# Output projection from high and low parts, w_out between the halves of gate 1, and gate 1 shared by GpSimd and ScalarE

## The chip, the cores and the metric

One Trainium2 chip, 8 cores. The sequence of 1,024 tokens is cut into 8 blocks of 128; each core computes one block from its own tokens and the 128 before them, with all weights loaded by itself, and the cores exchange nothing. The metric is the device time in microseconds of the slowest core. TensorE multiplies, VectorE, ScalarE and GpSimd work elementwise, SyncE (SP) issues the loads.

## The reference

One layer of a decoder with two head groups, in float32, `D_MODEL` = 1024, `D_FF` = 2816. What matters here:

```python
mod = (silu(c) @ w_ada + b_ada)
sh1, sc1, g1, sh2, sc2, g2 = split(mod, 6)
h = rmsnorm(x, g_norm1) * (1 + sc1) + sh1
q, k, v, gate_b, gate_c, xc = split(h @ w_in)
attn = banded_sink_attention(q, k, v, sinks, rel_bias)
conv = gate_b * causal_short_conv(gate_c * xc, conv_w)
merged = concatenate([rmsnorm(attn, g_attn_out), rmsnorm(conv, g_conv_out)])
x = x + g1 * (merged @ w_out)
h2 = rmsnorm(x, g_norm2) * (1 + sc2) + sh2
gate, up = split(h2 @ w_gu)
x = x + g2 * ((silu(gate) * up) @ w_down)
return rmsnorm(x, g_final)
```

`w_out` is 1024 x 1024. The gate g1 is a vector of 1024 numbers, each the dot product of silu(c) with a column of `w_ada`.

## The kernel before

**Loads.** All weights come through a ring of six slots of 2 MB (2048 KB in the profile) each, in the order written in `ORDER` (L72): four chunks `mod` for the first modulation with `kv` and `q` among them, three `conv`, `("gate", 0)` and `("gate", 1)` (the two halves of g1), `("wo", 0)` and `("wo", 1)` (the two column halves of `w_out`), three more `mod`, the first `gu`, the last `mod`, the rest of `gu`, then `w_down`. Chunk n lies in slot n modulo 6, so SP waits in `wait_slot` until chunk n - 6 has been used (for `conv` by the tile counts of `conv_done`, for `gate` and `mod` by the dots, for `wo` by `out_done`). `PARTS` says in how many transfers a chunk is loaded: four of 512 KB for `gate` and `mod`, one for `wo`. SP works strictly in this order.

**The modulation.** A block of a `mod` or `gate` chunk is 128x1024: 128 columns of `w_ada`, turned. VectorE multiplies it by silu(c) (`condb`) and sums along the row in one instruction (`dot`, L599; `dot_gate`, L617, which writes `raw` and counts `gate_dotted`). `finish_gate` (L625) adds the bias, TensorE spreads the column over the partitions (`spread_gate`, L850, into the banks `B_G1`), and ScalarE copies it into `row` (`make_gate`, L378).

**The stage around the change** (about 57 to 112 us). TensorE: scores, then the convolution's projection in four tiles (`conv_tile`, L916), with the turning of the probabilities and `pv` in between; the sums of squares of both groups (L956, L962); then `project` (L970), fp32 matmuls of `mT` (the merged activations, 8 tiles of 128x128) with the weights as they lie in the ring, two column halves of 8 products each; every fp32 product stands in the profile as two matmuls. VectorE: `gated_conv(i)` in six small steps with drains between them (L669 to L680), the two group norms and `merge_attn` (L706), `merge_conv` (L712), the dots, and `x1` (L732, L734) per half. ScalarE: `copy_c` (L428), which takes the first third of a conv tile out of PSUM, squares (`square_conv`, L439; L455), roots (`root_group`, L458). VectorE's order was, written out by hand: four `dot_gate(0, b)`, `finish_gate(0)`, `gated_conv(2)`, `merge_attn`, `gated_conv(3)`, `dot_gate(1, 0)`, `dot_gate(1, 1)`, `merge_conv`, `dot_gate(1, 2)`, `dot_gate(1, 3)`, `finish_gate(1)`, `make_pair(1, 0)`, first half of `x1`, `make_pair(1, 1)`, second half of `x1`. `x1` waits for `gate_made` and `out_done`.

**The FFN** already multiplies from parts: for a piece of weights ScalarE makes the high part (`high`, L498, a copy to fp32r), VectorE the low part (`low`, L753, weight minus high part), and TensorE forms three products, high x high and low activation x high weight (L993) and high activation x low weight (L999). It begins after the second norm, around 120 us. GpSimd has only the masks of the bias at 30 to 33 us and two products at the very end (L341, L343).

## Time and profile before

| | |
|---|---|
| time, 2 runs | 251.58 and 251.62 us, median 251.6 |
| the profiled execution's own time | 249.88 us |
| its span, slowest core (core 4) | 248.1 us |
| spans of the 8 cores | 246.1 to 248.1 us |
| TensorE busy | 210.7 us, 85% of the span |
| VectorE busy | 176.5 us, 71% |
| ScalarE busy | 119.5 us, 48% |
| GpSimd busy | 9.3 us, 4% |
| loaded | 74.54 MB, mean 303 GB/s |
| chain that ended last | TensorE 61%, VectorE 11%, DMA 10%, ScalarE 7% |

The span runs from the first to the last instruction of one profiled execution; all times below count from its start. A share of busy time is a mean over stages that differ. The chain is followed back from the last instruction to what released each step, and says where a saving could show. In a timeline, the bracket at the end of a row is the idle time before it and what ended it.

### The profile page before, as it was taken

To read this page: it belongs to the slowest core of one execution; us is meant where nothing else is said; L and a number is where in the kernel's file an instruction comes from. 1 tells how busy PE (TensorE), PEld (TensorE's weight loads), DVE (VectorE), ACT (ScalarE), POOL (GpSimd) and SP (SyncE) were. 2 spreads that over 40 slices of the span, in tenths; PEclk is the share of its full clock that TensorE was granted. 3 is DMA by queue.
4 is the path that set the end of the run, shared out by engine and by line. 5 is a ranking of instruction groups with operands and counts; after the bars stand their busy time and mean duration, and the time that the engine had idled before them with its cause. 6 is when DMAs were issued, how large, how long until landed. Compare 5 with 4: busy or idle time off the path is not lost.

```text
span 248.1 us, 2822 instructions; the slowest of 8 cores (246.1 to 248.1 us)
## 1 busy us (share of the span) xinstructions
PE 210.7 (85%) x953; PEld 166.7 (67%) x953; DVE 176.5 (71%) x305; ACT 119.5 (48%) x193; POOL 9.3 (4%) x13
## 2 busy tenths in 40 slices
PE   5099789889999969993648999999999997799980
PEld 1085679879997954442427888888888885488750
DVE  0199805426186479988999788888888969999543
ACT  2832320246841020015829866677776563475623
POOL 2000030000000000000000000000000000003500
PEclk9995559888888877886565888888888889998886
DMA  6999999999999999999999999999999999995002
GB/s 178 264 329 333 334 351 361 331 336 316 349 327 320 313 338 347 335 341 339 346 361 336 341 309 357 322 337 333 340 351 334 340 344 343 319 304 188 0 0 86
DMA packets 14466, 75.24 MB, mean 303 GB/s; under 512 B 1746, under 2 KB 1778, under 8 KB 11764
## 3 DMA queue, kind: packets, MB, share of 16 engines
q1 hardware_dynamic: 14256, 74.77, 90.1%
q10 hardware_dynamic: 196, 0.30, 0.4%
q8 instruction: 7, 0.11, 0.2%
q14 instruction: 7, 0.06, 0.1%
HBM read 74.54 MB, written 0.52 MB: 303 GB/s over the span
## 4 chain that ended last, share of the span: by engine, by line
PE 61%; DVE 11%; DMA 10%; ACT 7%; issue 4%; DVEq 2%; POOL 2%; ACTq 1%; SPq 1%
PE ps L993 20%; PE ps L916 10%; PE ps L999 10%; DMA ring<-w_mod 9%; PE ps L970 7%; DVE wlo L753 3%; ACT whi L498 3%; DVE ring L617 2%; DVE ring L599 2%; POOL x L341 2%; PE ps L942 2%; PE ps L842 2%; PE ps L856 1%; PE ps L860 1%; PE ps L1007 1%
## 5 line engine op out<-in xcount | busy, mean ns | idle before, releaser
L753 DVE TENSOR_TENSOR wlo<-ring,whi 128x1024 fp32r<-128x1024 f32 (+1 forms) x67 | 78.4, 1202 | 13.9 <-PE ps L999 10.3
L498 ACT ACTIVATE whi<-ring 128x1024 fp32r<-128x1024 f32 (+1 forms) x67 | 66.1, 1036 | 7.5 <-PE ps L999 7.5
L993 PE MATMUL ps<-whi,h 128*128 128x512 f32 x176 | 55.9, 457 | 7.0 <-ACT whi L498 4.1
L993 PEld LDWEIGHTS ps<-whi,h 128*128 128x128 f32 x176 | 39.2, 229 | 16.0 <-DVE h L746 8.6
L599 DVE SCALAR_TENSOR_TENSOR ring<-ring,condb 128x1024 f32<-128x1024 f32 x32 | 37.6, 1221 | 10.6 <-DMA ring<-w_mod 10.5
L999 PE MATMUL ps<-wlo,h 128*128 128x512 f32 x88 | 29.8, 446 | 0.0
L916 PEld LDWEIGHTS ps<-hT,ring 128*128 128x128 f32 x192 | 26.1, 223 | 1.1 <-issue 1.0
L916 PE MATMUL ps<-hT,ring 128*128 128x130 f32 (+1 forms) x192 | 26.4, 308 | 0.0
L993 PE MATMUL ps<-whi,act 128*128 128x512 f32 x86 | 25.4, 417 | 0.1
L999 PEld LDWEIGHTS ps<-wlo,h 128*128 128x128 f32 x88 | 19.9, 226 | 4.2
L993 PEld LDWEIGHTS ps<-whi,act 128*128 128x128 f32 x86 | 16.9, 202 | 3.9 <-ACT whi L498 0.6
L617 DVE SCALAR_TENSOR_TENSOR ring<-ring,condb 128x1024 f32<-128x1024 f32 x16 | 19.1, 1219 | 0.0
L970 PE MATMUL ps<-ring,mT 128*128 128x512 f32 x32 | 18.1, 731 | 0.0
L999 PE MATMUL ps<-wlo,act 128*128 128x512 f32 x43 | 14.6, 420 | 1.7 <-DVE wlo L753 1.7
L970 PEld LDWEIGHTS ps<-ring,mT 128*128 128x128 f32 x32 | 7.4, 237 | 9.1 <-issue 9.1
L378 ACT ACTIVATE row<-ps 128x512 f32<-128x512 f32 x4 | 2.4, 597 | 22.6 <-PE ps L850 22.6
L341 POOL TENSOR_TENSOR x<-x 128x512 f32<-128x512 f32 x1 | 4.5, 4454 | 194.1 <-DVE x L810 194.1
L999 PEld LDWEIGHTS ps<-wlo,act 128*128 128x128 f32 x43 | 8.4, 203 | 4.9 <-DVE wlo L753 3.4
L389 ACT ACTIVATE hT<-xT,mod 128x256 f32<-128x256 f32 x8 | 4.2, 591 | 13.5 <-DVE mod L610 13.4
L506 ACT ACTIVATE hid<-ps 128x256 f32<-128x256 f32 x11 | 4.2, 385 | 12.8 <-PE ps L999 12.8
L884 PE MATMUL ps<-hT,ring 128*128 128x256 f32 x16 | 6.5, 499 | 3.5 <-issue 2.7
L856 PE MATMUL ps<-ident,xn 128*128 128x128 f32 x16 | 3.4, 404 | 6.7 <-DVE xn L593 6.7
(125 smaller groups left out, 212.3 us busy)
## 6 DMA issues: line engine op xcount, KB each, us to landing
ring<-w_mod SPq DMA_DIRECT2D x32, 512.0 KB, 14.1
ring<-w_gu SPq DMA_DIRECT2D x7, 2048.0 KB, 26.2
ring<-w_down SPq DMA_DIRECT2D x20, 512.0 KB, 18.2
ring<-w_gate SPq DMA_DIRECT2D x16, 512.0 KB, 18.6
ring<-w_conv SPq DMA_DIRECT2D x3, 2048.0 KB, 33.3
ring<-w_gu SPq DMA_DIRECT2D x6, 1024.0 KB, 24.3
ring<-w_out SPq DMA_DIRECT2D x2, 2048.0 KB, 24.3
ring<-w_q SPq DMA_DIRECT2D x1, 2048.0 KB, 25.4
```

What stands on the lines that cost most here:

```text
L341: pool.tensor_tensor(x2g[:, c_], x2g[:, c_], x1[:, c_], ALU.add).then_inc(S["x2_begun"], 1)
L498: a.activation(whi[:, p % HIGHS, 0:tiles, :].rearrange("p k n -> p (k n)"), slot(chunk)[:, first * HALF:(first + tiles) * HALF], ACT.Copy) ...
L599: v.scalar_tensor_tensor(w, w, 1.0, condb[:], ALU.mult, ALU.mult, accum_out=raw[:, i, b:b + 1]).then_inc(S["mod_dotted"], 1)
L617: v.scalar_tensor_tensor(w, w, 1.0, condb[:], ALU.mult, ALU.mult, accum_out=raw[:, 2 * PAIRS + j, b:b + 1]).then_inc(S["gate_dotted"], 1)
L753: v.tensor_tensor(wlo[:, p % LOWS, 0:tiles, :].rearrange("p k n -> p (k n)"), slot(chunk)[:, first * HALF:(first + tiles) * HALF], whi[:, ...
L842: ins = pe.matmul(ps[:, B_COND + b, :], ones[0:1, :], condb[0:1, b * HALF:(b + 1) * HALF], start=True, stop=True)
L856: ins = pe.transpose(ps[:, 2 * t + k // 4, (k % 4) * P:(k % 4 + 1) * P], xn[:, t, k * P:(k + 1) * P], ident[:])
L884: pe.matmul(ps[:, B_KV, 0:TOK], kv[:, 0, k, :], hT[:, k, :], start=k == 0, **ends)
L916: ins = pe.matmul(ps[:, B_CONV[i % 2], m * TC:m * TC + width], w[:, tile % 4, k, :], hT[:, k, TOK - width:TOK], start=k == 0, stop=k == KC ...
L970: ins = pe.matmul(ps[:, B_WO[half], :], mT[:, m, :], w[:, m, :], start=m == 0, stop=m == KC - 1)
L993: pe.matmul(ps[:, bank, :], lhs[:, m, first_tile + q, :], whi[:, p % HIGHS, q, :], start=start and q == 0 and m == 0, stop=False)
L999: ins = pe.matmul(ps[:, bank, :], lhs[:, 0, first_tile + q, :], wlo[:, p % LOWS, q, :], start=False, stop=stop and q == tiles - 1)
```

## The change

It does five things together.

- The output projection: each half of `w_out` is split into four parts of two tiles. ScalarE copies each part to fp32r (`high_wo`), VectorE subtracts (`low_wo`); the merged activations `mT` are split likewise (`high_m`, `low_m`, two halves of 128x512). TensorE forms 3 fp32r products in place of one fp32 product, in the order first half of the rows for both column halves, then the second.
- `ORDER`: both chunks of `w_out` now lie between gate 1's halves, `("gate", 0), ("wo", 0), ("wo", 1), ("gate", 1)`, and are loaded in four parts each. A slot of `w_out` comes free with its lows, one of the first two gate halves with the sums.
- Gate 1's dots leave VectorE: GpSimd multiplies each block by `condb` in place, ScalarE sums it by a copy with an accumulator (`sum_gate`). The text of the kernel calls the halves of g1 gate 0 and gate 1.
- `finish_gate(1)` moves behind `make_pair(1, 0)` and waits for the sums. The spreading of gate 0 moves behind the first two quarters of the projection.
- Buffers: `hT`, `sq` and `norm` move so that the new parts find room (the low parts of `w_out` use `h2`'s and other free space), `x1T` goes, its square writes PSUM, and `y` has one buffer, not two.

```diff
--- before.py
+++ after.py
@@ -70,7 +70,7 @@
 MOD_BLOCKS = 4
 
 ORDER = [("mod", 0), ("mod", 1), ("mod", 2), ("kv",), ("q",), ("mod", 3)]
-ORDER += [("conv", 0), ("conv", 1), ("conv", 2), ("gate", 0), ("gate", 1), ("wo", 0), ("wo", 1)]
+ORDER += [("conv", 0), ("conv", 1), ("conv", 2), ("gate", 0), ("wo", 0), ("wo", 1), ("gate", 1)]
...
 for _chunk, _parts in (*((("mod", i), MOD_BLOCKS) for i in range(2 * PAIRS)), *((("gate", j), MOD_BLOCKS) for j in range(len(GATES))),
-                       (("gu", 0), 4), (("gu", 1), 2), (("gu", FG - 2), 2), (("gu", FG - 1), 2)):
+                       (("wo", 0), 4), (("wo", 1), 4), (("gu", 0), 4), (("gu", 1), 2), (("gu", FG - 2), 2), (("gu", FG - 1), 2)):
     PARTS[AT[_chunk]] = _parts
...
-            hT = sb("hT", [P, KC, TOK], F32, fa)
...
+            hT = sb("hT", [P, KC, TOK], F32, fa)
+            sq = sb("sq", [P, KC, P], F32, fa)
+            norm = sb("norm", [P, 2, 4, P], F32, fa)
...
             u = sb("u", [P, 2, TC], F32, fa)
-            y = sb("y", [P, 2, P], F32, fa)
+            y = sb("y", [P, P], F32, fa)
             conv = sb("conv", [P, CC, P], F32, fa)
-            sq = sb("sq", [P, KC, P], F32, fa)
             mT = sb("mT", [P, KC, P], F32, fa)
-            x1T = sb("x1T", [P, KC, P], F32, fa)
-            norm = sb("norm", [P, 2, 4, P], F32, fa)
+            wo_lo_own = sb("wo_lo_own", [P, 3, PT, HALF], F32R, fa)
+
+        with ExitStack() as fw:
+            wo_hi = sb("wo_hi", [P, 2 * PG, PT, HALF], F32R, fw)
+            wo_lo_qh = sb("wo_lo_qh", [P, 3, PT, HALF], F32R, fw)
+            m2 = sb("m2", [P, 2, KC, P], F32R, fw)
 
...
                     elif kind == "wo":
-                        sp.wait_ge(S["out_done"], which[0] + 1)
+                        sp.wait_ge(S["wo_lo"], PG * (which[0] + 1))
                     elif kind == "mod":
 
                         sp.wait_ge(S["mod_dotted"], MOD_BLOCKS * (which[0] + 1))
+                    elif which[0] < 2:
+                        sp.wait_ge(S["gate_summed"], MOD_BLOCKS * (which[0] + 1))
                     else:
-                        sp.wait_ge(S["gate_dotted"], MOD_BLOCKS * (which[0] + 1))
+                        sp.wait_ge(S["gate_dotted"], MOD_BLOCKS * (which[0] - 1))
...
+            pool.wait_ge(S["condb_made"], 1)
+            for j in range(2):
+                for b in range(MOD_BLOCKS):
+                    chunk = AT["gate", j]
+                    wait_loaded(pool, chunk, b)
+                    w = slot(chunk)[:, b * D:(b + 1) * D]
+                    pool.tensor_tensor(w, w, condb[:], ALU.mult).then_inc(S["gate_times"], 1)
...
+            def sum_gate(j, b):
+
+                a.wait_ge(S["gate_times"], MOD_BLOCKS * j + b + 1)
+                w = slot(AT["gate", j])[:, b * D:(b + 1) * D]
+                a.activation(w, w, ACT.Copy, accum_out=raw[:, 2 * PAIRS + j, b:b + 1]).then_inc(S["gate_summed"], 1)
+
+            def high_wo(p):
+
+                chunk, part = C_WO[p // PG], p % PG
+                wait_loaded(a, chunk, part)
+                a.activation(flat(wo_hi[:, p]), slot(chunk)[:, part * PT * HALF:(part + 1) * PT * HALF], ACT.Copy).then_inc(S["wo_hi"], 1)
+
+            def high_m(n):
+                a.wait_ge(S[("m_attn_made", "m_conv_made")[n]], 1)
+                a.activation(flat(m2[:, 0, 4 * n:4 * n + 4, :]), flat(mT[:, 4 * n:4 * n + 4, :]), ACT.Copy).then_inc(S["m_hi"], 1)
...
@@ -450,7 +484,14 @@
             copy_pT(0)
             copy_pT(1)
             square_conv(1)
+            sum_gate(0, 0)
+            sum_gate(0, 1)
+            high_wo(0)
+            high_wo(1)
             copy_c(2)
+            sum_gate(0, 2)
+            high_wo(2)
+            high_wo(3)
             a.wait_ge(S["pv_done"], 2)
             a.activation(sq[:, 0:AC, :].rearrange("p j n -> p (j n)"), ps[:, B_ATTN, :], ACT.Square).then_inc(S["attn_squared"], 1)
             def root_group(n):
@@ -459,9 +500,18 @@
 
             square_conv(2)
             root_group(0)
+            sum_gate(0, 3)
+            high_wo(4)
             copy_c(3)
+            high_m(0)
             square_conv(3)
+            high_wo(5)
             root_group(1)
+            high_wo(6)
+            high_wo(7)
+            high_m(1)
+            for b in range(MOD_BLOCKS):
+                sum_gate(1, b)
 
             make_gate(0, 0, B_G1[0])
             make_gate(0, 1, B_G1[1])
@@ -469,7 +519,7 @@
 
             for half in range(2):
                 a.wait_ge(S["x1_made"], half + 1)
-                a.activation(x1T[:, 4 * half:4 * half + 4, :].rearrange("p k n -> p (k n)"), x1[:, half * HALF:(half + 1) * HALF], ACT.Square,
+                a.activation(ps[:, B_G1[half], :], x1[:, half * HALF:(half + 1) * HALF], ACT.Square,
...
+                if sub == 0:
+                    v.wait_ge(S["gate_summed"], MOD_BLOCKS * (j + 1))
...
-                bank, uu, yy = ps[:, B_CONV[i % 2], :], u[:, i % 2, :], y[:, i % 2, :]
+                bank, uu, yy = ps[:, B_CONV[i % 2], :], u[:, i % 2, :], y[:]
...
-            for b in range(MOD_BLOCKS):
-                dot_gate(0, b)
+            def low_wo(p):
+
+                chunk, part = C_WO[p // PG], p % PG
+                v.wait_ge(S["wo_hi"], p + 1)
+                v.tensor_tensor(wo_lo[p], slot(chunk)[:, part * PT * HALF:(part + 1) * PT * HALF].rearrange("p (k n) -> p k n", n=HALF),
+                                wo_hi[:, p], ALU.subtract).then_inc(S["wo_lo"], 1)
+
+            def low_m(n):
+                v.wait_ge(S["m_hi"], n + 1)
+                k = slice(4 * n, 4 * n + 4)
+                v.tensor_tensor(m2[:, 1, k, :], mT[:, k, :], m2[:, 0, k, :], ALU.subtract).then_inc(S["m_lo"], 1)
+
+            low_wo(0)
+            low_wo(1)
+            gated_conv(2)
+            low_wo(2)
+            low_wo(3)
+            merge_attn()
             finish_gate(0)
-            gated_conv(2)
-            merge_attn()
+            low_wo(4)
             gated_conv(3)
-            dot_gate(1, 0)
-            dot_gate(1, 1)
+            low_m(0)
+            low_wo(5)
             merge_conv()
-            dot_gate(1, 2)
-            dot_gate(1, 3)
+            low_wo(6)
+            low_m(1)
+            low_wo(7)
+            make_pair(1, 0)
             finish_gate(1)
-            make_pair(1, 0)
             for half in range(2):
...
             conv_tile(3, 1, 3)
-            spread_gate(0, B_G1[0])
             pe.wait_ge(S["conv_squared"], CC)
             for i in range(CC):
                 ins = pe.matmul(ps[:, B_RMS[1], 0:P], ones[:], sq[:, AC + i, :], start=i == 0, stop=i == CC - 1)
             ins.then_inc(S["conv_summed"], 1)
 
-            def project(half, first, last):
-
-                wait_loaded(pe, C_WO[half])
-                w = slot(C_WO[half]).rearrange("p (k n) -> p k n", k=KC)
-                for m in range(first, last):
-                    ins = pe.matmul(ps[:, B_WO[half], :], mT[:, m, :], w[:, m, :], start=m == 0, stop=m == KC - 1)
+            def project(half, n):
+
+                for p in range(half * PG + 2 * n, half * PG + 2 * n + 2):
+                    pe.wait_ge(S["wo_hi"], p + 1)
+                    for q in range(PT):
+                        k = PT * (p % PG) + q
+                        for m in range(2):
+                            if m == 1 and q == 0:
+                                pe.wait_ge(S["m_lo"], n + 1)
+                            pe.matmul(ps[:, B_WO[half], :], m2[:, m, k, :], wo_hi[:, p, q, :], start=k == 0 and m == 0, stop=False)
+                    pe.wait_ge(S["wo_lo"], p + 1)
+                    for q in range(PT):
+                        k = PT * (p % PG) + q
+                        ins = pe.matmul(ps[:, B_WO[half], :], m2[:, 0, k, :], wo_lo[p][:, q, :], start=False, stop=k == KC - 1)
                 return ins
 
-            pe.wait_ge(S["m_attn_made"], 1)
-            project(0, 0, AC)
-            pe.wait_ge(S["m_conv_made"], 1)
-            project(0, AC, KC).then_inc(S["out_done"], 1)
-            project(1, 0, AC)
+            pe.wait_ge(S["m_hi"], 1)
+            project(0, 0)
+            project(1, 0)
+            spread_gate(0, B_G1[0])
+            pe.wait_ge(S["m_hi"], 2)
+            project(0, 1).then_inc(S["out_done"], 1)
             spread_gate(1, B_G1[1])
-            project(1, AC, KC).then_inc(S["out_done"], 1)
+            project(1, 1).then_inc(S["out_done"], 1)
...
-        "w_out": np.stack([tiles(out_rows[:, h * HALF:(h + 1) * HALF]).reshape(P, -1) for h in range(2)]),
+        "w_out": np.stack([in_parts(tiles(out_rows[:, h * HALF:(h + 1) * HALF]), "wo", h) for h in range(2)]),
```

## Rows read from the trace of the kernel before

**Rows 1.** The page: GB/s that the DMA engines moved, 40 slices of 6.2 us

```profile
GB/s 178 264 329 333 334 351 361 331 336 316 349 327 320 313 338 347 335 341 339 346 361 336 341 309 357 322 337 333 340 351 334 340 344 343 319 304 188 0 0 86
```

**Rows 2.** Chain that ended last: start us, length us, engine, line, instructions

```profile
71.20 6.41 PE ps L916 x48
...
82.23 1.06 PE ps L956 x8
...
92.21 13.54 PE ps L970 x24
105.75 1.06 PE ps L850 x8
106.82 4.22 PE ps L970 x8
111.13 0.69 DVE x L732
...
141.60 2.10 PE ps L993 x8
...
233.36 1.34 PE ps L993 x4
```

**Rows 3.** VectorE's timeline: start us, length us, line, operation, tiles, idle before

```profile
67.47 0.29 DVE L669 TENSOR_TENSOR u<-ps,gate_c 128x130 f32<-128x130 f32 x1 [4.66 <-ACT gate_c L428]
...
69.39 0.29 DVE L680 TENSOR_TENSOR conv<-ps,y 128x128 f32<-128x128 f32 x1
...
83.74 0.35 DVE L692 TENSOR_SCALAR norm<-ps,mean 128x128 f32<-128x128 f32 x1 [3.58 <-ACT norm L458]
...
87.91 0.29 DVE L669 TENSOR_TENSOR u<-ps,gate_c 128x130 f32<-128x130 f32 x1 [0.66 <-ACT gate_c L428]
...
92.65 0.35 DVE L692 TENSOR_SCALAR norm<-ps,mean 128x128 f32<-128x128 f32 x1 [0.27 <-ACT norm L458]
...
98.65 1.22 DVE L599 SCALAR_TENSOR_TENSOR ring<-ring,condb 128x1024 f32<-128x1024 f32 x1
...
111.13 0.69 DVE L732 TENSOR_TENSOR x<-ps,row 128x512 f32<-128x512 f32 x1 [0.81 <-PE ps L970]
```

**Rows 4.** ScalarE's timeline, the same columns

```profile
77.64 0.28 ACT L428 ACTIVATE gate_c<-ps 128x130 f32<-128x130 f32 x1 [5.18 <-PE ps L916]
...
107.87 0.19 ACT L472 ACTIVATION_READ_ACCUMULATOR x1T<-x 128x1 f32 x1
...
129.73 4.83 ACT L498 ACTIVATE whi<-ring 128x1024 fp32r<-128x1024 f32 x5
```

**Rows 5.** SP's timeline: from the first issue of a run, its length

```profile
49.00 5.37 SPq L244 DMA_DIRECT2D ring<-w_gate  x8
54.41 15.04 SPq L244 DMA_DIRECT2D ring<-w_out  x2
```

**Rows 6.** Loads by issue at 49.0, 54.4, 69.1: size, us to landing

```profile
ring<-w_gate SPq DMA_DIRECT2D x1, 512.0 KB, 15.7
...
ring<-w_out SPq DMA_DIRECT2D x1, 2048.0 KB, 28.0
...
ring<-w_out SPq DMA_DIRECT2D x1, 2048.0 KB, 20.5
```

**Rows 7.** Timelines of GpSimd (POOL), then of VectorE beside it

```profile
227.15 4.45 POOL L341 TENSOR_TENSOR x<-x 128x512 f32<-128x512 f32 x1 [194.08 <-DVE x L810]
232.44 1.29 POOL L343 TENSOR_TENSOR x<-x,row 128x512 f32<-128x512 f32 x1 [0.83 <-ACT ps L547]
...
226.98 3.49 DVE L753 TENSOR_TENSOR wlo<-ring,whi 128x1024 fp32r<-128x1024 f32 x3
...
233.34 1.46 DVE L753 TENSOR_TENSOR wlo<-ring,whi 128x1024 fp32r<-128x1024 f32 x1 [2.87 <-ACT whi L498]
```

**Rows 8.** VectorE by stretch: us, busy (instructions), TensorE clock, DMA share, GB/s

```profile
62.00:84.00 22.00, 10.66 (x30) 0.81 1.02 334
84.00:112.00 28.00, 24.82 (x59) 0.77 0.98 334
```

More of the change, by code:

```diff
@@ L195, in flat @@
             return ap.rearrange("p a b -> p (a b)")
+        wo_lo = [flat(h2[:, 0]), flat(h2[:, 1]), flat(wo_lo_own[:, 0]), flat(wo_lo_own[:, 1]), flat(wo_lo_own[:, 2])]
+        wo_lo = [lo.rearrange("p (k n) -> p k n", k=PT) for lo in wo_lo + [flat(wo_lo_qh[:, m]) for m in range(3)]]
         stage = ring[:, SLOTS - 1, :]
@@ L215, in hymba_block @@
             x_summed rooted mean_made x_scaled x_turned xT_copied
-            gate_dotted gate_column gate_spread mod_dotted mod_made gate_made h_made
+            gate_times gate_summed gate_dotted gate_column gate_spread mod_dotted mod_made gate_made h_made
             kv_done kv_copied q_done q_copied scores_done scores_read max_ready probs_ready den_ready probs_normed
             probs_turned pT_copied pv_done attn_squared attn_summed conv_done group_rooted
-            c_copied conv_made conv_squared conv_summed m_attn_made m_conv_made
+            c_copied conv_made conv_squared conv_summed m_attn_made m_conv_made wo_hi wo_lo m_hi m_lo
             out_done x1_made x1_inv x1_squared x1_scaled x1_turned h2_hi h2_lo
```

## Prediction

> **What bounds the kernel now.** I read the page first, then the chain of waits in order of time, then VectorE's and ScalarE's timelines around the output projection, then the few rows that GpSimd has, and last the times from issue to landing of the loads involved.
>
> The page's row of the DMA engines [rows 1] shows 304 to 361 GB/s in every slice from 3 to 36; slice 37 (223.3 to 229.5 us) has 188 GB/s and the next ones none, so the last load lands at about 227 us of 248.1. But the last pieces of weights are multiplied from 233.36 us on [rows 2]. So the weights are all there some 6 us before they are wanted: the loads are not what ends last now, and a delay of the compute comes out at the end in full, while a gain of up to about 6 us could too.
>
> The chain [rows 2] runs through TensorE: convolution tiles at 71.2, the output projection at 92.2 (24 halves of fp32 matmuls, 13.54 us), the spreading of gate 1's second half at 105.75, eight more halves until 111.0, then VectorE's `x1` (L732) at 111.13, and from there on through the second norm into the FFN, where eight fp32r products take 2.10 us with no gap. Read alone, it says that a faster projection starts everything behind it sooner. VectorE's timeline [rows 3] says otherwise. From 84 to 112 us VectorE is busy 24.82 of 28 us [rows 8]; the idle time before the second merge at 92.65 is 0.27 us, and after it two dots of gate 1, the pairs 4 and 5 of the modulation and the first half of `x1` follow without a gap, and before L732 at 111.13 it had sat idle only 0.81 us. TensorE and VectorE end this stage almost together. Whatever TensorE saves, `x1` can come at most 0.8 us sooner unless VectorE's own queue gets shorter.
>
> **The parts of the change, without GpSimd's price first.**
>
> TensorE. Out: 32 halves of fp32 matmuls, 13.54 + 4.22 = 17.8 us [rows 2]. In: 16 x 3 = 48 fp32r matmuls of the FFN's shape, 2.10 / 8 = 0.263 us each, 12.6 us. TensorE saves 5.1 us. Its last part, `project(1, 1)`, stands behind the spreading of gate 1's second half, and that waits for `finish_gate(1)` on VectorE, which now comes after `make_pair(1, 0)`. It would end near 105.0 + 1.06 + 12 x 0.263 = 109.3, not 111.0: 1.8 us ahead, but off the path.
>
> VectorE. Out: eight dots (L617). In: eight `low_wo` of the same 1.15 us pitch (L753, three in 3.49 us [rows 7]) and two `low_m` of 128x512, each 0.69 as L732 is, 0.6 without what overlaps the next [rows 3]. Four of the lows run before `merge_attn` at 83.74, where the four dots of gate 0 went and 3.58 us were still idle [rows 3]. The others lie on the path. In turn: `finish_gate(0)` and `low_wo(4)` after `merge_attn` push `gated_conv(3)` from 87.91 to 88.6; so the convolution's squares, their sum on TensorE and `merge_conv` slip by 0.75; `low_m(0)` and `low_wo(5)` fit ahead of the merge. After it come `low_wo(6)`, `low_m(1)`, `low_wo(7)`, 1.15 + 0.6 + 1.15 = 2.9 us, where two dots and a column took 2.55. `make_pair(1, 0)` starts at 98.65 + 0.75 + 0.35 = 99.8. That is 1.15 late; the second half of `x1` had 0.81 of idle to give. Sum: +0.35 us.
>
> ScalarE gets eight `high_wo`, 0.97 us each by pitch, eight sums, each a copy of that size plus the 0.19 of the accumulator read [rows 4], thus 1.15, and two `high_m` of 0.6: 18 us in an engine that stood idle 5.18 us before `copy_c(2)` alone. In those 5.18 us two sums and two highs (4.2) fit; two highs and a sum after `copy_c(2)` (77.64) end at 81.1, and the square of the attention (0.6) then ends before TensorE takes it up at 82.23 [rows 2]. I cost it at nothing; if the cover were gone, `copy_c(2)` is late first, then `gated_conv(2)`. `high_wo(5)` stands ahead of `root_group(1)` and costs it up to 0.4, counted in the 0.75. The square that now writes PSUM costs 0.6 like the one before; bounds 0 to +0.1.
>
> The DMA queue. `w_out` (now eight parts) takes the place of gate 1 and lands from about 71 us on, some 6 us sooner per half than 54.4 + 28.0 = 82.4 and 69.1 + 20.5 = 89.6 [rows 5, 6], ahead of `high_wo(0)` at 75. Gate 1 goes where half 1 was: issued at 69.1 as its slot comes free, landing part by part until 89.6. Behind them on SP's queue: mod 6 waits for gate 0's sums (about 85, before `gated_conv(3)`'s tiles are through, which mod 5 in front of it waits for), gu 0 for the lows of `w_out` half 0 (about 83), mod 7 for those of half 1 (about 100 instead of 101.4), gu 1 for gate 1's sums. What is issued ahead of mod 7 is 14.5 MiB from gate 0's first landing (49.0 + 15.7 = 64.7) on; at 334 GB/s [rows 8] it keeps the engines busy until about 110. So the queue stays fed if `low_wo(7)` ends before about 108; later than that the loads fall behind by as much, against the 6 us that they have at the end. Nothing.
>
> **GpSimd's price.** Here I choose. The profile has two products on GpSimd [rows 7], both of 128x512. One took 1.29 us. The other started 0.17 us after the first of three back-to-back subtractions of VectorE, took 4.45 and ended 1.13 us after the last of them. It stood still while VectorE read two operands in SBUF. The other way round, VectorE's subtraction at 233.34 started while GpSimd's 1.29 us product still had 0.39 us to go and took 1.46 where they take 1.22. Each engine blocks the other. The Trainium skill (SBUF — State Buffer, "Who interferes with whom") calls the pair of ports that the two share an exclusive lock, held for the whole instruction, which VectorE takes with two inputs in SBUF; the trace agrees, 4.45 against 1.29 us.
>
> A block of a gate is 128x1024: 2 x 1.13 = 2.26 to 2 x 1.29 = 2.58, I take 2.4, eight of them 19.2 us of lock. (The Trainium skill, GPSIMD Engine Reference, "Elementwise — side-by-side cycle accounting", has 4497 ns for 2048 elements, so an estimate of 2.25 per block; by that the sum below is about 1 us less.)
>
> Gate 0: its first part lands at 64.7 and the next ones 1.6 us apart (eleven parts' worth until 82.4), by 69.5 the last [rows 5, 6]. The first two blocks run from 64.8 to 69.6. `gated_conv(0)`, 67.47 to 69.68 [rows 3], runs into the second. TensorE's tile 2 waits for it and could spare 69.7 to 71.2, 1.5 us. Kind bound: once VectorE has the pair it keeps it through its short waits, `gated_conv(0)` ends at 71.4, tile 2 is 0.3 late, and the last two blocks run in the idle time until 78.3, where they hold up `low_wo(0)` and with it the conv chain, so that `gated_conv(2)` ends near 82.8, not 80.1. 
>
> Gate 1: its four blocks land from 84 to 89.6, where VectorE has no idle time. Kind bound: blocks slip in only beside steps with one operand in SBUF or a wait (the start of each merge, `mT` from PSUM, the first and last step of `gated_conv(3)`). Followed through so, `merge_attn` ends at 89.8, `low_wo(4)` at 92.3, `gated_conv(3)` at 96.6, `low_m(0)` at 99.3, `merge_conv` at 104.0, `low_wo(7)` at 107.0, and `x1`'s second half starts at 118.6: **+7.5** with gate 0's share. Hard bound: all four fall into the drains of `gated_conv(2)`, which ends at 95.7 in place of 80.1; followed through, `low_wo(7)` ends at 114.1 and the second half of `x1` starts at 125.6: **+14.5**.
>
> The only rows in which GpSimd waits show that three subtractions in a row did not let it in, which is nearer to the kind bound; the drains are a gap that those rows don't have. I take +9.
>
> **Sum.** Span 248.1 + 9 = 257.1. The profiled execution's own time is 249.88, its span and 1.8 around it; the median of the runs, 251.6, is 1.7 above that. 257.1 + 1.8 + 1.7 = **260.6 us**, +3.6%. From 112 us on nothing absorbs it: the pairs 6 and 7 follow on VectorE and the FFN on TensorE, in the same order and sizes as now.
>
> **Rivals.**
>
> (a) GpSimd and VectorE hardly meet: the blocks run in VectorE's 11 us of idle time from 62 to 84 and beside its steps later. For it: VectorE is busy 10.66 of 22 us there [rows 8]. Against it: gate 1's blocks land when VectorE is busy 24.82 of 28. Then only the +0.35 is left: 252.0, not slower. It decides if the blocking costs under 4.7 us at `x1`.
>
> (b) The hard bound throughout: GpSimd wins every drain. 248.1 + 14.5 + 3.5 = 266.1.
>
> (c) GpSimd is starved instead: VectorE's lows and dots from 104 on follow each other without a gap, as the three subtractions did, so a block or two of gate 1 come only when VectorE itself waits in `finish_gate(1)`. Each costs there 2.4 plus one 1.15 sum; two blocks 6 us, 257.6. It leaves the conv chain alone; it is inside my range.
>
> (d) TensorE was the bound after all, and its 1.8 us come through, with no blocking: at most the 0.8 us of idle, 250.8.
>
> **Chances.** Lock between its bounds (with c): 0.66, own range 256 to 266. (a): 0.20. (b) or beyond: 0.10. (d): 0.04. The range that leaves out two in ten is 252 to 267. This kernel's runs lie so close that about 2% is what can be told from no change, 5 us, a bound of 256.6: slower 0.70 (most of the lock case, and b), within 2% 0.27 (a, d, the lock's lowest end), faster 0.03.
>
> **What the profile after would show.** GpSimd's eight products: 2.3 to 2.6 us each where VectorE idles, 3 to 6 where it works. VectorE's steps of `gated_conv` (0.29 us and the like now) with one of 1 to 2.5 us among them, or idle time with GpSimd as its releaser. The last `low_wo` near 107 to 110, L732's second half near 120, and TensorE waiting ahead of the second gate spread. The projection's 48 products at 0.26 us. The forecast is wrong if the products of GpSimd take 2.4 us while VectorE's steps keep their length; it is too low if each drain lets a block in, and too high if the blocks of gate 0 are through before 67.5.

## The result and the profile after

The changed kernel takes 263.86 us (median of 11 runs, 261.49 to 265.13) against 251.6 us (10 runs, 250.39 to 252.22): a ratio of 1.0489, 95% interval 1.0449 to 1.0529, slower. The profiled execution took 264.58 us with a span of 262.6. The forecast was 260.6 us, in a range of 252 to 267, with slower as the likeliest direction. A chip shows two states, one some per cent slower than the other; ratios here compare only runs in the faster one, and where an experiment had a single such run no ratio is given.

The page of the kernel after: its span, the busy row of the engines, TensorE's clock and the GB/s in 40 slices (6.6 us each), the shares of the chain that ended last, and the group of GpSimd's products.

```profile
span 262.6 us, 2889 instructions; the slowest of 8 cores (255.8 to 262.6 us)
...
PE 212.3 (81%) x969; PEld 175.8 (67%) x969; DVE 191.4 (73%) x299; ACT 136.6 (52%) x219; POOL 25.7 (10%) x21
...
PEclk9995578888857875688556588888888888888886
...
GB/s 177 293 322 328 342 334 349 344 342 339 331 320 315 286 196 285 321 223 310 320 334 347 327 342 347 334 326 349 324 343 338 323 348 297 286 296 41 0 0 80
...
PE 47%; DVE 25%; DMA 10%; ACT 8%; DVEq 4%; issue 3%; ACTq 1%; SPq 1%
...
L355 POOL TENSOR_TENSOR ring<-ring,condb 128x1024 f32<-128x1024 f32 x8 | 18.6, 2360 | 41.5 <-DMA ring<-w_gate 41.5
```

Three things stand out. GpSimd, 10% busy, has eight products of 2.36 us, as costed. The chain that ended last is 25% VectorE. And the GB/s row has a dip at slices 14 to 18 (85 to 118 us) that [rows 1] doesn't have: loads wait there for compute, where before they kept coming.

Where the time went is in the timelines of core 1, the slowest. First GpSimd, then VectorE, then TensorE; columns as in [rows 3].

```profile
64.53 9.27 POOL L355 TENSOR_TENSOR ring<-ring,condb 128x1024 f32<-128x1024 f32 x4 [31.22 <-DMA ring<-w_gate]
84.12 9.35 POOL L355 TENSOR_TENSOR ring<-ring,condb 128x1024 f32<-128x1024 f32 x4 [10.32 <-DMA ring<-w_gate]
...
68.56 0.66 DVE L724 TENSOR_SCALAR u<-u,col 128x2 f32<-128x2 f32 x1
69.30 2.29 DVE L727 TENSOR_SCALAR y<-u,col 128x128 f32<-128x128 f32 x1
71.67 2.71 DVE L730 SCALAR_TENSOR_TENSOR y<-u,col,y 128x128 f32<-128x128 f32 x2
...
84.53 1.98 DVE L724 TENSOR_SCALAR u<-u,col 128x2 f32<-128x2 f32 x1
86.59 2.29 DVE L727 TENSOR_SCALAR y<-u,col 128x128 f32<-128x128 f32 x1
88.95 4.66 DVE L730 SCALAR_TENSOR_TENSOR y<-u,col,y 128x128 f32<-128x128 f32 x2
93.69 0.29 DVE L732 TENSOR_TENSOR conv<-ps,y 128x128 f32<-128x128 f32 x1
...
111.25 1.22 DVE L771 TENSOR_TENSOR wo_lo_qh<-ring,wo_hi 128x1024 fp32r<-128x1024 f32 x1
...
118.13 0.69 DVE L800 TENSOR_TENSOR x<-ps,row 128x512 f32<-128x512 f32 x1
...
124.61 0.69 DVE L800 TENSOR_TENSOR x<-ps,row 128x512 f32<-128x512 f32 x1
...
74.81 9.00 PE L984 MATMUL ps<-hT,ring 128*128 128x130 f32 x48 [2.89 <-DVE conv L732]
...
103.55 2.08 PE L1029 MATMUL ps<-sq,ones 128*128 128x128 f32 x8 [9.79 <-ACT sq L457]
...
111.21 1.22 PE L1041 MATMUL ps<-wo_hi,m 128*128 128x512 f32 x4
```

GpSimd's first four products run from 64.53 to 73.80, right through the first convolution. The taps of that convolution take 0.23, 0.29 and 2 x 0.39 us elsewhere in the same profile; here they take 0.66, 2.29 and 2.71. The second four, 84.12 to 93.47, lie on `gated_conv(2)`, and there each of its four steps takes some 2 us more: 1.98, 2.29 and 4.66 for two. The steps start 2.36 us apart (86.59, 88.95), one GpSimd product apart: in every drain between two of these steps one product gets in. That is the rule that the prediction called the hard bound. On cores 0, 2, 3 and 4 three of the four blocks fall on steps of `gated_conv(2)` and one on a `low_wo` behind it; on core 5 `gated_conv(2)` was just over, and they fall on two lows and the attention's merge. `gated_conv(2)` lasts 9.8 us (84.16 to 93.98); `gated_conv(0)` took 2.2 from 67.47 on in [rows 3].

Before, `x1`'s second half started at 111.13 on the slowest core [rows 3], and over the eight cores at 110.37 on average. Now it is 124.61, and 123.86 on average: 13.5 us later. The spans, on average over the cores, grew from 247.2 to 260.6 us, 13.4. So, averaged over the cores, the whole loss is made before `x1`. The slowest core's span grew by 14.5 us, the median of the runs by 12.3.

The chain of waits of core 1 in order of time shows the same on the path, where [rows 2] had TensorE's projection.

```profile
74.81 9.01 PE ps L984 x48
...
86.59 2.29 DVE y L727
88.95 2.30 DVE y L730
...
124.70 0.60 DVE x L800
```

The 13.9 us by which `gated_conv(2)` ends later than before (93.98 against the 80.1 of the prediction) split in three. TensorE's convolution tile 2 starts 3.6 us later (74.81; 71.20 on [rows 2]), since it waits 2.89 us for the held-up first convolution. It then takes 9.00 us for the same 48 matmuls that took 6.41, 2.6 more. And the steps of `gated_conv(2)` themselves take 7.6 more. Over the eight cores tile 2 starts about 4 us later on average and lasts 7.84 to 9.00 us, so 2.6 is the largest of its losses and 1.3 the smallest. The second of the three is a cost that the prediction doesn't have. Core 1 by stretch: length, then busy time and instructions of TensorE, its weight loads, VectorE, ScalarE and GpSimd, then the granted clock, DMA share and GB/s:

```profile
74.80:78.00 3.20, 3.19 (x14) 3.19 (x15) 1.66 (x6) 3.20 (x5) 0.00 (x0) 0.50 1.01 333
78.00:81.00 3.00, 3.00 (x16) 3.00 (x16) 0.76 (x1) 3.00 (x6) 0.00 (x0) 0.51 0.97 307
81.00:84.00 3.00, 3.00 (x24) 2.82 (x24) 1.60 (x2) 0.31 (x2) 0.00 (x0) 0.81 0.99 341
84.00:112.00 28.00, 18.21 (x94) 15.09 (x90) 25.30 (x39) 12.77 (x22) 9.35 (x4) 0.70 0.92 273
```

After the 2.89 us in which TensorE stood idle, its granted clock is 0.50, 1.2 GHz, for the first 6.2 us of the tile, with TensorE busy all the time, and 0.81 of 2.4 GHz after that. Before, the stretch around this tile had 0.81 [rows 8], with no idle time ahead of the tile. VectorE is busy 25.30 of 28 us in 84 to 112, time in which it is held included, and the DMA engines move 273 GB/s there, not 334 [rows 8].

### The profile page after: what moved, and what is told of

It is laid out like the page before. It is cut to its first block, busy times and chain, and to the rows that moved or that the text cites. A ratio compares the mean times of both kernels' runs of the same rounds, so it can differ in the third digit from the quotient of the medians.

```text
span 262.6 us, 2889 instructions; the slowest of 8 cores (255.8 to 262.6 us)
## 1 busy us (share of the span) xinstructions
PE 212.3 (81%) x969; PEld 175.8 (67%) x969; DVE 191.4 (73%) x299; ACT 136.6 (52%) x219; POOL 25.7 (10%) x21
## 4 chain that ended last, share of the span: by engine, by line
PE 47%; DVE 25%; DMA 10%; ACT 8%; DVEq 4%; issue 3%; ACTq 1%; SPq 1%
PE ps L1069 22%; PE ps L1075 12%; DMA ring<-w_mod 9%; DVE ring L649 5%; PE ps L984 3%; DVE y L730 3%; DVE wlo L821 3%; DVE ring L667 2%; DVE y L727 2%; PE ps L910 1%; PE ps L928 1%; PE ps L924 1%; ACT s L438 1%; ACT whi L548 1%; DVEq L654 1%
## 5 line engine op out<-in xcount | busy, mean ns | idle before, releaser
L821 DVE TENSOR_TENSOR wlo<-ring,whi 128x1024 fp32r<-128x1024 f32 (+1 forms) x67 | 80.3, 1227 | 12.8 <-PE ps L1075 11.9
L649 DVE SCALAR_TENSOR_TENSOR ring<-ring,condb 128x1024 f32<-128x1024 f32 x32 | 37.6, 1221 | 11.0 <-DMA ring<-w_mod 10.8
L984 PE MATMUL ps<-hT,ring 128*128 128x130 f32 (+1 forms) x192 | 28.9, 325 | 2.9 <-DVE conv L732 2.9
L984 PEld LDWEIGHTS ps<-hT,ring 128*128 128x128 f32 x192 | 28.3, 239 | 4.2 <-DVE conv L732 3.2
L1069 PE MATMUL ps<-whi,act 128*128 128x512 f32 x86 | 26.9, 437 | 0.0
L355 POOL TENSOR_TENSOR ring<-ring,condb 128x1024 f32<-128x1024 f32 x8 | 18.6, 2360 | 41.5 <-DMA ring<-w_gate 41.5
L1069 PEld LDWEIGHTS ps<-whi,act 128*128 128x128 f32 x86 | 18.4, 219 | 3.5
L359 POOL TENSOR_TENSOR x<-x 128x512 f32<-128x512 f32 x1 | 2.2, 2196 | 147.2 <-DVE x L878 147.2
L407 ACT ACTIVATE hT<-xT,mod 128x256 f32<-128x256 f32 x8 | 4.2, 590 | 14.0 <-DVE mod L660 13.9
L1041 PE MATMUL ps<-wo_hi,m 128*128 128x512 f32 x32 | 10.9, 470 | 0.0
L1029 PE MATMUL ps<-sq,ones 128*128 128x128 f32 x8 | 2.1, 441 | 9.8 <-ACT sq L457 9.8
L667 DVE SCALAR_TENSOR_TENSOR ring<-ring,condb 128x1024 f32<-128x1024 f32 x8 | 9.7, 1216 | 0.0
```

The costliest lines, as they stand in the source:

```text
L355: pool.tensor_tensor(w, w, condb[:], ALU.mult).then_inc(S["gate_times"], 1)
L649: v.scalar_tensor_tensor(w, w, 1.0, condb[:], ALU.mult, ALU.mult, accum_out=raw[:, i, b:b + 1]).then_inc(S["mod_dotted"], 1)
L667: v.scalar_tensor_tensor(w, w, 1.0, condb[:], ALU.mult, ALU.mult, accum_out=raw[:, 2 * PAIRS + j, b:b + 1]).then_inc(S["gate_dotted"], 1)
L821: v.tensor_tensor(wlo[:, p % LOWS, 0:tiles, :].rearrange("p k n -> p (k n)"), slot(chunk)[:, first * HALF:(first + tiles) * HALF], whi[:, ...
L984: ins = pe.matmul(ps[:, B_CONV[i % 2], m * TC:m * TC + width], w[:, tile % 4, k, :], hT[:, k, TOK - width:TOK], start=k == 0, stop=k == KC ...
L1041: pe.matmul(ps[:, B_WO[half], :], m2[:, m, k, :], wo_hi[:, p, q, :], start=k == 0 and m == 0, stop=False)
```

## Experiments

"Starts of `x1`" below is the start of its second half on VectorE's timeline, averaged over the eight cores; 110.37 before, 123.86 after. Ratios are against runs of the kernel before on the same chip, with 95% intervals. The first four experiments share one chip, the next three and the first run of v1 a second, the last four a third. The starts are compared across chips, and a start can differ by the chip alone: the same kernel, v1, has it at 107.70 on the second chip, with a granted clock of 0.90 to 1.00 in 74 to 84 us, and at 111.20 on the third, with 0.81. So differences of up to some 3.5 us in the starts of the second chip prove nothing by themselves.

**Is it GpSimd's products at all?** All of the change stays; the product covers 8 of 1024 columns only; the other columns are left unmultiplied.

```diff
-pool.tensor_tensor(w, w, condb[:], ALU.mult)
+pool.tensor_tensor(w[:, 0:8], w[:, 0:8], condb[:, 0:8], ALU.mult)
```

> The changed kernel, but GpSimd multiplies 8 of the 1,024 columns of each block of gate 1's two halves, not all (seven eighths and more of the product are left out, ScalarE still sums whole blocks); waits, copies, loads and the three-product projection stay. Lock theory (each GpSimd product holds up VectorE's steps for about 2.3 us): VectorE's steps of gated_conv are 0.3 us again, the second half of x1 starts near 111.5 us, time 252 (250 to 254). Rival, ScalarE's longer queue or VectorE's added subtractions are the cost: the second half of x1 stays near 120 or later, time 259 or more.

Measured: 251.19 us, ratio 1.0066 (1.0009 to 1.0124). Starts of `x1` 110.54. On core 5, VectorE's taps and TensorE's tile 2:

```profile
79.45 0.23 DVE L724 TENSOR_SCALAR u<-u,col 128x2 f32<-128x2 f32 x1
79.75 0.28 DVE L727 TENSOR_SCALAR y<-u,col 128x128 f32<-128x128 f32 x1
80.11 0.78 DVE L730 SCALAR_TENSOR_TENSOR y<-u,col,y 128x128 f32<-128x128 f32 x2
...
71.37 5.91 PE L984 MATMUL ps<-hT,ring 128*128 128x130 f32 x48 [1.34 <-DVE conv L732]
```

The taps are back at 0.23, 0.28 and 2 x 0.39, and tile 2 at 5.91 us after a short idle. All the rest of the change (three products in place of fp32, the highs and lows of `w_out` and `mT`, the order of the loads, the sums on ScalarE) is worth 0.2 us at `x1` together, and 0.7% in time. So nearly all of the 13.5 us are the products.

**Which gate's?** The product is cut to 8 columns for one gate, as above, under `if j == 1` and under `if j == 0`.

> The changed kernel, with GpSimd's product in full for gate half 0 and cut to 8 of 1,024 columns for half 1. Lock theory: gated_conv(0) keeps steps of up to 2.3 us, TensorE's conv tile 2 starts 3.5 us late and runs at a lower granted clock, gated_conv(2) starts near 83.5 and is undisturbed; time about 256.5 (254.5 to 258.5). Rival, only the blocks of half 1 matter since TensorE has slack for the first: 253 or less.

Measured, gate 0's products only: starts of `x1` 117.49, 7.0 later than the 110.54 without products on this chip. The times lie at 250.28 to 260.33 us (5 runs, median 257.42; the one with the profile is the 250.28), and no ratio can be given.

> The changed kernel, with GpSimd's product cut to 8 of 1,024 columns for gate half 0 and in full for half 1. Lock theory: gated_conv(2) is over (about 80.5 us) before half 1's blocks land (84 on); the blocks then fall between the steps of the attention merge and beside the lows, 9.3 us of lock of which VectorE's idle time and its steps on PSUM hide some 4: about 257 (255 to 260). Rival, the loss comes from gated_conv(2) alone: 253 or less.

Measured, gate 1's only: 257.59 us in the profiled execution (4 runs, 257.42 to 258.01) against 249.01 (247.3 to 251.11) before on this chip; no ratio. Starts of `x1` 118.68, 8.1 later than without products. Alone, the gates cost 7.0 and 8.1 us; together, in the changed kernel, 13.3, which is 1.8 less than their sum. As expected, `gated_conv(2)` was over before gate 1's blocks landed (80.6 against 86.0 us on core 5), and the blocks held up `gated_conv(3)` in its place.

What may give the first such a spread, the second shows inside one execution. Its cores 0, 1, 6 and 7 have spans of 245.3 to 247.7 us, its cores 2 to 5 of 254.6 to 255.1. The row of 150 to 200 us (the FFN) of core 0, then that of core 5:

```profile
150.00:200.00 50.00, 50.00 (x231) 41.02 (x230) 46.65 (x55) 38.56 (x51) 0.00 (x0) 1.00 0.99 333
...
150.00:200.00 50.00, 50.00 (x199) 41.51 (x198) 41.64 (x48) 35.85 (x46) 0.00 (x0) 0.81 0.99 332
```

At a clock of 1.00 TensorE does 231 matmuls in 50 us, at 0.81 it does 199. The first four cores had 1.00 there, the other four 0.81. And the chain of core 0 has a piece that the chains of the other cores don't have:

```profile
206.22 19.21 DMA ring<-w_down
```

Core 0 catches up with its loads and waits for them. The run without products, on the same chip, also had four cores at 1.00 and four at 0.81. From it to this one the four at 1.00 start `x1` 8.2 us later and end only 1.3 us later on average; the four at 0.81 start it 8.0 us later and end 6.7 us later. At 1.00 most of the delay is absorbed; that the loads are what absorbs it is seen on core 0 alone. In the profiled executions of the kernels before and after, all cores had 0.81 from 150 to 200 us, and there it came out in full.

**Is VectorE the bound, or TensorE?** The split projection is kept, the gates' dots go back to VectorE, GpSimd does nothing.

```diff
-                    pool.tensor_tensor(w, w, condb[:], ALU.mult).then_inc(S["gate_times"], 1)
...
-                sum_gate(1, b)
...
+            for b in range(MOD_BLOCKS):
+                dot_gate(0, b)
...
+            for b in range(MOD_BLOCKS):
+                dot_gate(1, b)
```

> The split projection alone: the changed kernel with both gate halves' dots back on VectorE (half 0's before the first low_wo, half 1's after low_wo(7)), nothing of them on GpSimd or ScalarE. Theory that VectorE is the bound of this stage: TensorE still saves 5 us of matmuls, but four dots more lie on VectorE's path, 4.6 us, and the added lows 1.2: second half of x1 near 116.5, time 257 (255.5 to 258.5). Rival, TensorE was the bound: 250 or less.

Measured: 255.43 us in the profiled execution (4 runs, 254.7 to 255.43) against 249.01 (247.3 to 251.11); no ratio, and slower in every run, though a little less than expected. Starts of `x1` 115.72, +5.3. Eight lows of 1.15 us and two halves of `m` of 0.6 are 10.4 us more on VectorE, and TensorE's projection is shorter by 5. The start moves with the first and is not pulled back by the second: VectorE is the bound, with about half of its new work in idle time. On core 5 it has no idle time from 92.51 us until `x1`'s second half at 115.25. Against the run without products (110.54) it has eight dots more, four of them on the path behind `low_wo(7)`, 4.6 us of the 5.2.

**One operand in place of two.** GpSimd multiplies its block by 1.0, which reads one tensor; the factor of the conditioning is left out.

```diff
-pool.tensor_tensor(w, w, condb[:], ALU.mult)
+pool.tensor_scalar(w, w, 1.0, None, ALU.mult)
```

> The changed kernel with GpSimd's product of two tensors replaced by a multiplication with the constant 1 (the product with silu(c) is left out), one operand in SBUF, which should take about 1.1 us per block as the masks of 128x1024 did (1.09), not 2.36. Lock theory, the price goes with the time that GpSimd holds the ports: VectorE's steps are held up to 1.1 us each, the second half of x1 starts at 112 to 115 us, ratio 1.005 to 1.025. Rival, a fixed cost per GpSimd instruction or per semaphore: near 124 and 1.05. If an operation with one operand does not block VectorE at all: 110.5 and 1.007, as in e1_no_product.

Measured: 253.15 us (251.69 to 254.36), ratio 1.0307 (1.0219 to 1.0394). Starts of `x1` 113.33, as expected; the ratio is above what was expected. GpSimd's timeline on core 6, then VectorE's:

```profile
64.71 2.77 POOL L355 TENSOR_SCALAR ring<-ring 128x1024 f32<-128x1024 f32 x1 [28.90 <-DMA ring<-w_gate]
...
69.39 0.90 DVE L727 TENSOR_SCALAR y<-u,col 128x128 f32<-128x128 f32 x1
70.38 1.42 DVE L730 SCALAR_TENSOR_TENSOR y<-u,col,y 128x128 f32<-128x128 f32 x2
```

The instruction takes 2.77 us, longer than the product's 2.36, not the 1.1 that I had assumed. But VectorE's tap beside it takes 0.90, not 2.29: it is held for some 0.6 us, far less than the GpSimd instruction lasts. So what holds a step for long is the two-operand form, which keeps VectorE out for all of its 2.36 us. How much of the whole loss is the form's stays open: by the starts 3.0 us of 13.5 are left, by the ratio 7.5 us where the change had 12.3, and the changed kernel was not run on this chip.

**Is it the place of gate 1's blocks?** They are held until `gated_conv(2)` is through.

```diff
+if j == 1 and b == 0:
+    pool.wait_ge(S["conv_made"], 3)
```

> The changed kernel, but GpSimd starts half 1's blocks only after gated_conv(2) is done (about 86 us on). Core 5 of the changed kernel's profile did so by chance and had the second half of x1 2.7 us earlier than the others. Theory that the drains between small steps are what costs: gated_conv(2) takes 2.2 us again, the blocks then meet back-to-back subtractions, which hold them off, and the attention merge; the second half of x1 near 121, ratio about 1.035. Rival, the lock time as such counts wherever it falls: 124 and 1.05.

Measured: 262.53 us, ratio 1.0696 (1.064 to 1.0752). Starts of `x1` 122.56, where 121 was expected, and the ratio was expected near 1.035. The start is 1.3 earlier than with the change, less than chips differ by, and the ratio is higher than the change's; its time, 262.53, is close to the 263.86 of the change, while the kernel before is faster on this chip. Whether holding the blocks back is better or worse is open. GpSimd, then VectorE, core 2:

```profile
86.24 11.26 POOL L357 TENSOR_TENSOR ring<-ring,condb 128x1024 f32<-128x1024 f32 x4 [12.14 <-DVE conv L734]
...
86.08 4.51 DVE L773 TENSOR_TENSOR wo_lo_own<-ring,wo_hi 128x1024 fp32r<-128x1024 f32 x2
...
90.78 0.93 DVE L747 RECIPROCAL norm<-norm 128x128 f32<-128x128 f32 x1
91.78 1.17 DVE L749 TENSOR_TENSOR norm<-norm 128x128 f32<-128x128 f32 x1
93.03 2.27 DVE L751 TENSOR_TENSOR norm<-norm 128x128 f32<-128x128 f32 x1
95.38 2.27 DVE L753 SCALAR_TENSOR_TENSOR norm<-norm 128x128 f32<-128x128 f32 x1
```

`gated_conv(2)` is back at 2.2 us, and two lows and three steps of the merge are held instead: 4.51 us for two lows of 2.36, and 1.17, 2.27 and 2.27 for steps of 0.29. Not every step is held: the reciprocal takes 0.93 us, as it does alone, though GpSimd's second product runs until about 92.8. The four blocks cost VectorE 7.0 us here and 7.6 in `gated_conv(2)` on core 1 of the changed kernel, so the theory that the small steps of a convolution are the costly place falls. VectorE has hardly any idle time from 84 us on, and a block costs it 1.7 to 1.9 us of its own 2.36 in either place.

**GpSimd alone.** The kernel before, with its fp32 projection, and the gates' products on GpSimd with the sums on ScalarE; VectorE's eight dots of these gates go.

> The other part of the change alone: the kernel before with its fp32 projection and its load order, in which GpSimd multiplies and ScalarE sums gate 1's halves and VectorE has none of their dots. VectorE is relieved of 9.2 us of dots. Lock theory: gated_conv(0) is held up as in e2_gate0_only, half 1's blocks follow from 74 to 84 us and meet little, conv tile 2 starts 3.5 us late and everything of TensorE with it, x1's second half near 116, ratio 1.02 to 1.03. Rival, that relieving VectorE pays: x1's second half at 110 or earlier, ratio 1.00 or less.

Measured: 253.35 us, ratio 1.0324 (1.027 to 1.0378), a little above what was expected. Starts of `x1` 114.10, +3.7 against the kernel before on another chip; by the ratio the loss is 8 us. GpSimd, VectorE and TensorE, core 2:

```profile
64.31 18.57 POOL L347 TENSOR_TENSOR ring<-ring,condb 128x1024 f32<-128x1024 f32 x8 [28.63 <-DMA ring<-w_gate]
...
71.43 4.62 DVE L702 SCALAR_TENSOR_TENSOR y<-u,col,y 128x128 f32<-128x128 f32 x2
...
78.37 2.28 DVE L699 TENSOR_SCALAR y<-u,col 128x128 f32<-128x128 f32 x1
...
76.48 8.61 PE L934 MATMUL ps<-hT,ring 128*128 128x130 f32 x48 [7.42 <-DVE conv L704]
```

Gate 1's blocks have no `w_out` ahead of them here, so all eight products run in one piece, 64.31 to 82.88, across all of `gated_conv(0)` and nearly all of the next one. VectorE is relieved of eight dots, 9.2 us, and the kernel is still 3.2% slower. So moving the dots loses even without the new lows. Here too the tile after the long idle is slow: 8.61 us for 48 matmuls after 7.42 us of idle. Neither half of the change wins alone.

**Moving VectorE's dots.** Both versions are built on the kernel before, with nothing on GpSimd. In v1, the dots of gate 0 and 1 go into VectorE's idle time before 84 us [rows 8], two of gate 0's ahead of `gated_conv(0)`, two of gate 1's ahead of `gated_conv(2)`; pair 5 comes ahead of `x1`'s first half and two of pair 6's dots between the halves; and TensorE projects the attention's rows of the first half before it sums the convolution's squares.

```diff
+            dot_gate(0, 0)
+            dot_gate(0, 1)
...
-            for b in range(MOD_BLOCKS):
-                dot_gate(0, b)
+            dot_gate(0, 2)
+            dot_gate(0, 3)
             finish_gate(0)
...
+            gated_conv(2)
```

> The kernel before (fp32 projection, old load order, nothing on GpSimd), reordered: VectorE's dots of gate half 0 stand in its idle time before gated_conv(0) and those of half 1 around gated_conv(2), where they had stood on the path after 90 us; TensorE multiplies the attention rows of the first column half before it sums the convolution's squares; two dots of pair 6 stand between the halves of x1. Theory that VectorE's order is the bound of the stage: the second half of x1 starts near 108.5 (110.4 before), the FFN's steady part some 3 to 4 us earlier, ratio 0.985 (0.975 to 0.995). Rival, the loads or TensorE bind as soon as VectorE does not: 1.00.

Measured: 247.04 us, ratio 1.0048 (1.0011 to 1.0086): no gain, where 0.985 was expected. Starts of `x1` 107.70, with a clock of 0.90 to 1.00 in 74 to 84 us. That chip has no profile of the kernel before, so the start has nothing to be compared with. Repeated on another chip, beside copies of the kernels before and after:

> The kernel before, unchanged, for its profile on the same chip as the next three and to see how far two copies of one kernel differ: ratio 1.000, within 0.005.

Measured: 251.1 us, ratio 1.0011 (0.9985 to 1.0037), starts of `x1` 110.76. Its clock in 74 to 84 us is 0.81 on all cores.

> The changed kernel, unchanged, on the same chip: the second half of x1 some 13.5 us later than in the kernel before on every core. If the FFN's granted clock is what differs from chip to chip, the ratio moves with it (1.045 to 1.065) while that difference stays. If the ratio stays at 1.049, e6_held_back is really slower than the changed kernel.

Measured: 264.3 us, ratio 1.0534 (1.0486 to 1.0582), starts of `x1` 124.19. The loss repeats: +13.4 us at `x1`.

> The kernel before with VectorE's dots early, again. Theory that x1's 3 us are lost behind it: the FFN's steady part starts 3 to 4 us earlier than in b2_before_again core by core, and the slowest core ends within 1 us of it, because one core is late from the loads on; ratio 1.000 to 1.005. If the first ratio came from that chip: 0.985 to 0.995.

Measured: 251.17 us, ratio 0.9994 (0.9971 to 1.0016), starts of `x1` 111.20. The ratio is near what was expected, but not for the reason given: `x1` does not start earlier at all (110.76 before on this chip). VectorE, then TensorE, core 1:

```profile
94.77 0.35 DVE L694 TENSOR_SCALAR norm<-ps,mean 128x128 f32<-128x128 f32 x1 [3.21 <-ACT norm L458]
...
112.08 0.68 DVE L735 TENSOR_TENSOR x<-ps,row 128x512 f32<-128x512 f32 x1
...
100.49 8.58 PE L970 MATMUL ps<-ring,mT 128*128 128x512 f32 x16
```

VectorE now stands idle for 3.2 us ahead of the convolution's merge at 94.77, since TensorE does eight of the projection's matmuls, 4.4 us, before the sum that the merge needs. From there to `x1`'s second half it works without a gap, while the projection is over at 109.07, 3 us earlier. The room that the moved dots left is lost in that wait, and the projection's end does not bind `x1`. v1 with TensorE's old order was not run. Behind `x1` VectorE idles 0.3 to 0.8 us ahead of each of the subtractions of `h` and of the first lows, while the four dots of pair 7 run together from 124 on. v2 is v1 with two of these four dots moved up into those gaps (`PAIRS` is 4).

```diff
 low_h2(0)
+dot(2 * PAIRS - 1, 0)
 low_h2(1)
 low(0)
+dot(2 * PAIRS - 1, 1)
 low_h2(2)
 low(1)
-make_pair(1, 3)
+dot(2 * PAIRS - 1, 2)
+dot(2 * PAIRS - 1, 3)
+finish_pair(1, 3)
```

> v1 with two of pair 7's dots between VectorE's subtractions of h2, in 2.1 us of idle time there: the FFN's steady part another 1 to 2 us earlier. If VectorE's queue is still the bound, ratio 0.005 below v1_again's; if the end is set elsewhere by now (the down projection's dots and subtractions, the loads), the same ratio.

Measured: 248.63 us (247.26 to 249.02), ratio 0.9894 (0.9859 to 0.993). TensorE's timeline of core 1 at the first FFN weights behind pair 7, of v2:

```profile
130.09 1.83 PE L1002 MATMUL ps<-whi,h 128*128 128x512 f32 x4 [2.01 <-ACT whi L498]
```

and of the repeated kernel before:

```profile
132.00 2.04 PE L993 MATMUL ps<-whi,h 128*128 128x512 f32 x4 [4.05 <-ACT whi L498]
```

The wait ahead of these matmuls went from 4.05 to 2.01 us, and they start 1.9 us sooner, with the same start of `x1` on this core (112.23 and 112.22). v1 had 3.88 us of wait there. The gain is 1.1%, with an interval clear of 1 but under the 2% that the prediction took as what can be told from no change. It is 15.7 us less than the changed kernel takes on the same chip. Whether v2 needs v1's part at all was not tested.

## Why the prediction was right or wrong

**GpSimd's price, +9 us: the step that was too small.** Measured is +13.5 at `x1`, near the hard bound of +14.5. The step said that the rows with a waiting GpSimd were "nearer to the kind bound", since three subtractions in a row had kept it out [rows 7]. That was no guide to this stage: with steps 2.36 us apart, each drain of 0.08 us in the convolutions let one block in, and blocks got in between two lows as well, where there is no drain. Rival (b), given 0.10, is what happened at `gated_conv(2)`. Its 3.5 us beyond the span made 266.1; measured 263.86. The products themselves did not get longer where VectorE works, 3 to 6 us, as the prediction's list of signs had it: their mean is 2.36 us, and it is VectorE's steps that wait.

**The sum: nearer than its steps, by luck.** The forecast is 3.3 us too low, but the slowest core's span was forecast at 257.1 and measured at 262.6, 5.5 us more. The median of the runs was put 1.7 us above the profiled execution, as before the change; it came 0.7 below it, which took 2.4 us of the error back.

**Gate 0's share.** The hard bound had tile 2 4.7 to 4.9 us late. It was 3.6, because the first product began before the convolution did. Then the tile lasted 2.6 us more at the lower clock, which no step had; so the place came out 6.2 late on core 1, not 4.8. The last two blocks did not go into idle time up to 78.3, as the kind bound had it, but right behind the first two, across the taps.

**Gate 1's share.** The hard bound had `gated_conv(2)` end at 95.7 and `low_wo(7)` at 114.1; measured 93.98 and 112.5. The kind bound's 107.0 is out. The cost hardly depends on the place: 7.0 to 7.6 us for four blocks on `gated_conv(2)`, on the merge or on lows.

**The part without GpSimd, +0.35 us.** Right within what can be told: with the product cut away `x1` moved by 0.2, and the time by 0.7%. That TensorE's 5.1 us are off the path is right too; the 24 products ahead of the gate spread ran from 105.28 to 112.95, some 0.3 us each where the prediction had 0.26. TensorE had stood idle for 9.79 us, and the first six took 0.45 us each, at a granted clock of 0.50; from 109.63 us on, at 0.80, they take 0.26. VectorE as the bound was tested by giving it the dots back: +5.3 us.

**The DMA queue, "Nothing".** Right in effect, not in all of its working. Its condition was that `low_wo(7)` ends before about 108; it ended at 112.5, mod 7 went out at 112.49 and not near 100, and the GB/s fell to 223 in slice 18. The end is 13.4 us late where `x1` is 13.5, so no loss by the loads reached it; that the 6 us in hand at the end are what took it up was argued, not tested.

**"From 112 us on nothing absorbs it."** Right for these runs: +13.5 at `x1`, +13.4 at the end. It holds only while TensorE's clock is 0.81 in the FFN. At 1.00 a delay of 8.2 us came out as 1.3 at the end, on four cores of one execution. The prediction did not see that a part of its loss hung on this.

**The rivals.** (a) fell: the blocking cost 13 us at `x1`. (c) did not happen; in this stage GpSimd isn't starved by VectorE's work, it alternates with it. (d) fell: with the product cut away TensorE's saving did not bring `x1` forward (+0.2 us).

The Trainium skill (SBUF — State Buffer, "Who interferes with whom") calls the pair of ports that VectorE and GpSimd share an exclusive lock, held for the whole instruction. For the two-operand product the trace agrees: a tap of 0.29 us takes 2.29. Its form with one operand held VectorE for 0.6 of its 2.77 us, and there the measurement decides.

## What to carry to other kernels

Ask of every product moved to GpSimd how much idle time its neighbour VectorE has in the stretch where it will run, by its data's arrival, and count each block beyond that at most of its length on VectorE (1.7 to 1.9 us of 2.36 here), whether VectorE's steps are long or short. A product of 2.36 us in the place of a dot of 1.15 is then a loss even where it frees VectorE of the dot. And look at the clock of the stage behind the change: a delay of 8 us nearly vanished on cores whose TensorE had a granted clock of 1.00, and came out nearly in full at 0.81, where TensorE was busy all the time.
